# Reordered first mixer and token-major denominators in the last mixer of a two-layer hybrid decoder step

## Chip, cores and metric

One core of one Trainium2 chip runs the whole inference step in one launch. The metric is device time in microseconds (us). The kernel before took 1488.31 us, the median of three runs (1488.25 to 1488.41).

## What is computed

A prompt of 256 tokens and 8 sample sequences of 4 new tokens each (32 tokens) go through two decoder layers with shared weights, all in fp32, model width 1024. Each layer is a half-weighted SwiGLU, a mixer, and a half-weighted SwiGLU (width 2816), each with a norm before and after and a residual. The mixer of layer 0 (the "first mixer") has two branches beside each other: sparse attention and an RWKV-7 recurrence. The mixer of layer 1 (the "last mixer") has retention and an mLSTM.

Sparse attention: an indexer scores all keys for a query; the best 64 (prompt) or 256 (sample) keys are kept, and a softmax over 8 heads runs over those. The sample part reads its keys and values from a paged cache of 1024 past tokens:

```python
isc = einsum(relu(einsum(qi, ki)), wi)           # indexer
vals, sel = top_k(isc, topk)
p = softmax(where(valid, q @ kg, -inf)); out = p @ vg
```

RWKV-7, for each token: `S = S * w + (S a) b^T + v k^T`, `y = S r`, with `z = zb + (prev - zb) * mu` (the "mixing"), a decay `w` from a small product (the decay products), a rate `a` from another (the rate products), and keys normalised by their length over 64 dimensions: `kk = kk * rsqrt(max(sum(kk*kk), 1e-24))`. The kernel computes it in chunks of 64 tokens, through Gram products of scaled keys, rates and queries and the inverse of a triangular matrix.

mLSTM, for each head, with `A` the weighted scores, `C` and `n` the state, `m_j` a running maximum:

```python
num = einsum(A, v) + sc * (q C);  den = sum(A) + sc * (q . n)
h = num / maximum(abs(den), exp(-m_j))
```

## The kernel before

**Layout.** Activations lie feature-major: 128 features on the partitions, the 288 tokens (256 + 32) in the columns. Weights stream from HBM through a ring of four 1 MB slots; VectorE splits each into a high and a low part, and each product is made of three fp32r products (`three_products`, L189). The program (L2925) is a row of stages: SwiGLU, first mixer (`dsa_stage`, L1490), output projection, SwiGLU, SwiGLU, last mixer (`cd_stage`, L2163), output projection, SwiGLU. Each of the five engines has one instruction stream, written out by hand in order; engines wait for each other on counting semaphores (`wait_ge`). The eight PSUM banks are `B[0]` to `B[7]`.

**First mixer, attention side.** After the projection and the index scores, TensorE (`tensor`, L1643) loops over the eight heads of the prompt (L1753): scores of head h plus the mask, then the transposes of the weights of head h-1 (`probs_out`, L1712), then the values of head h-2 (`values`, L1722). `key_scores(g)` (L1733) multiplies the sample queries with the key pages of four sequences; it is called at the end of heads 2 and 7 (L1768). It waits for all pages of its sequences and raises `kv_used` by 2 for each half, on which SyncE asks for further pages (L1608 to L1617). VectorE (L1944) does for each head the maximum, a reciprocal and, from head 3 on, for every second head the copy of the values out of PSUM (`out`, L2009), and fills the time between with rounds of top-eight over the sample's index scores (`top_eight`, L2021); the tuple `ROUNDS` (L1461) says how many rounds are done before each head. Then it merges the four quarters of the sorted scores (`merge_quarters`, L2030), finds the threshold (before head 7) and makes the sample mask (`select`, L2061), and after it the copy of the last heads. ScalarE (L1848) does the exponentials, scales the weights of a head by `ri` (`norm`, L1896, its instruction is L1900) and copies the key scores out.

**Then, on TensorE** (L1774 to L1840), in this order: six products that spread the sample mask (L1781); `decay_products`; transposes of the weights of the first four sequences (`weights_transposed(0)`); their values over pages 0 to 3; `rate_products`; `weights_transposed(1)`; their values over pages 4 to 7 and the new tokens; `key_squares`; values of the other four sequences over pages 0 to 3; `key_norms`; the rest of those values; `value_products`; transposes of the heads; `chunk_products`.

**First mixer, recurrence side** (`recurrence`, L764). GpSimd issues eight loads of constants (`first_loads`), eight moves of index scores, the load of `wa2` (`lora_loads`, L830), then the mixing (`mixing`, L857, 27 operations in a row, which wait for all nine loads), three memsets (`zeros`), and later products. VectorE's `inputs` (L924) makes the key factors `f1`, the decays `e1`, `e2`, `e3`, waits for the key squares, takes their maximum, scales (`scaled`, L945), takes the reciprocal of the lengths (L959), multiplies the keys with the spread norms (L962), and makes the rates side `AR` and the keys side `BK`. ScalarE's `lora_out` (L1095) does the sigmoids of decays and rates, `decays` (L1105) the square of the keys, three exponentials (L1110 to L1113) and the square root of the key squares (L1115). `chunk_products` (L1242) transposes the keys side, then makes ten Gram products in banks 4 and 5 in turn (L1257, g counts them), five more (L1265) and five that multiply with the values (L1279); VectorE (`chunks`, L972) and ScalarE (L1135) take them out.

**Last mixer** (`cd_stage`). TensorE (L2607) makes the weighted scores `scT[:, 4+h]` (keys on the partitions, prompt queries in the columns) and `scs` (the sample's own). Then:
- squares of the retention output (`squares`, L2722) for its variance; four products that spread the row `gem` of a head over 128 partitions (L2736); transposes of the keys (L2741); `spread` (L2728) of the inverse deviations of heads 0 and 1;
- for two heads at a time (`hp`, L2749) the numerators in bank 2h, and with a matrix of ones as weights the denominators in bank 2h+1, spread over all partitions by that (`sides`, L2757 to L2772). The second pair waits until VectorE has used all four spreads (`var_used` 4, L2753);
- means, state products, squares of the mLSTM heads, and the output products.

VectorE (L2454 on): `reciprocal_rows(0)` (L2456), weighted keys `kws` (L2473), `normalised(h)` for heads 0 to 3 with `low_part(h-1)` between, then for each mLSTM head (L2486):

```python
ln(dve.scalar_tensor_tensor(hd[:, :], den, -1.0, emj[:, h], ALU.mult, ALU.max))
ln(dve.tensor_tensor(hd[:, :], den, hd[:, :], ALU.max))
ln(dve.reciprocal(hr[:, :], hd[:, :]))
dve.tensor_tensor(hN[:, 4 + h], num, hr[:, :], ALU.mult).then_inc(S["h_done"], 1)
```

each of 128 x 288. ScalarE (L2565 on): the square root `deviation(0)`, four exponentials `emj` of 128 x 288, the four gates (L2574), eight masked copies of `kws` into `KB` (L2578), `high_part(h)` of heads 0 to 3 (L2580), 32 scalings of the old state (L2590), one weight slot's high part, the squares of the mLSTM heads (L2599). `low_part(h)` on VectorE waits for `high_part(h)`.

## Time and profile before

| | |
|---|---|
| median of 3 runs | 1488.31 us (1488.25 to 1488.41) |
| the profiled execution, its own time | 1493.08 us |
| its span, first to last instruction | 1491.3 us |
| mean granted clock of TensorE | 0.961 |
| TensorE busy | 1423.1 us (95%) |
| VectorE busy | 1090.3 us (73%) |
| ScalarE busy | 326.3 us (22%) |
| GpSimd busy | 357.8 us (24%) |

The first mixer's stretch of the change lies between 380 and 600 us of the span, the last mixer's between 1160 and 1260 us. In the rows, PE is TensorE's matmuls, DVE is VectorE, ACT ScalarE, POOL GpSimd. A row of a timeline gives the start in us from the span's start, the time in us, engine, line, operation, output<-inputs and shapes, how often, and in brackets the idle time before it with what ended it. A granted clock of 1.00 is 2.4 GHz, of 0.50 is 1.2 GHz.

### The profile page before, as it was taken

How to read it: one execution, taken by the hardware profiler on the slowest of the kernel's cores; microseconds unless marked ns; L12 is line 12 of the kernel's file. 1: busy time of each engine (PE TensorE's matmuls, PEld its weight loads, DVE VectorE, ACT ScalarE, POOL GpSimd, SP SyncE). 2: the span in 40 equal slices, each digit the busy share in tenths (PEclk: the TensorE clock that was granted, in tenths of full speed). 3: DMA queues.
4: the chain of work that ended last, by engine and by line, in shares of the span. 5: the costliest groups of instructions: out<-in, count | busy, mean ns of one | idle time of the engine just before them, and what ended most of it. 6: DMA issues, size and time to landing. Idle time of an engine off the chain costs nothing.

```text
span 1491.3 us, 28287 instructions
## 1 busy us (share of the span) xinstructions
PE 1423.1 (95%) x11458; PEld 1299.8 (87%) x11458; DVE 1090.3 (73%) x1392; ACT 326.3 (22%) x650; POOL 357.8 (24%) x304
## 2 busy tenths in 40 slices
PE   6999999999878998899999999999999999999997
PEld 6999999995433797899999999999996669999997
DVE  7977677667876647788768597769577577787764
ACT  3111102004334332321111221110202362211110
POOL 2533112000630021253321243321200002443310
PEclk9999999999987988999999999999999679999998
DMA  8443542655867102544426344445161315444142
GB/s 312 143 168 113 198 149 100 221 198 187 293 218 272 60 4 95 213 170 169 169 93 237 117 175 169 141 138 209 69 226 59 141 37 207 153 159 161 66 157 89
DMA packets 62698, 233.14 MB, mean 156 GB/s; under 512 B 9003, under 2 KB 18544, under 8 KB 45580
## 3 DMA queue, kind: packets, MB, share of 16 engines
q1 hardware_dynamic: 50426, 224.56, 42.1%
q10 hardware_dynamic: 11554, 6.37, 1.5%
q8 instruction: 69, 1.13, 0.3%
q0 software_dynamic: 624, 0.87, 0.2%
q14 instruction: 25, 0.20, 0.0%
HBM read 225.54 MB, written 6.10 MB: 155 GB/s over the span
## 4 chain that ended last, share of the span: by engine, by line
PE 49%; DVE 5%; POOL 2%; ACT 1%; DMA 1%; issue 1%; POOLq 0%; DVEq 0%; SPq 0%
PE psum L191 15%; PE psum L193 15%; PE psum L192 14%; DVE x L393 1%; DVE pair_hi L177 1%; DMA ring<-in_w_gu 1%; DVE ring_r L186 1%; DVE hidden_hi L389 1%; DVE rstd L297 1%; POOL hidden L305 0%; POOL hidden L307 0%; PE psum L351 0%; PE psum L2725 0%; PE psum L2656 0%; DMA ring<-in_w_cd 0%
## 5 line engine op out<-in xcount | busy, mean ns | idle before, releaser
L191 PE MATMUL psum<-x_hi_r,pair_hi 128*128 128x288 f32 x1736 | 516.5, 298 | 5.7 <-DVE up L598 2.7
L193 PE MATMUL psum<-x_hi_r,ring_r 128*128 128x288 f32 x1736 | 515.2, 297 | 0.0
L192 PE MATMUL psum<-x_lo_r,pair_hi 128*128 128x288 f32 x1608 | 474.8, 295 | 0.0
L186 DVE TENSOR_TENSOR ring_r<-ring,pair_hi 128x2048 fp32r<-128x2048 f32 (+1 forms) x127 | 340.6, 2682 | 4.3
L191 PEld LDWEIGHTS psum<-x_hi_r,pair_hi 128*128 128x128 f32 x1736 | 329.0, 190 | 8.4 <-issue 7.9
L193 PEld LDWEIGHTS psum<-x_hi_r,ring_r 128*128 128x128 f32 x1736 | 328.5, 189 | 0.0
L192 PEld LDWEIGHTS psum<-x_lo_r,pair_hi 128*128 128x128 f32 x1608 | 303.4, 189 | 0.3
L191 PE MATMUL psum<-hidden_hi_r,down_hi 128*128 128x288 f32 x704 | 208.4, 296 | 0.0
L192 PE MATMUL psum<-hidden_r,down_hi 128*128 128x288 f32 x704 | 207.7, 295 | 0.0
L193 PE MATMUL psum<-hidden_hi_r,down_r 128*128 128x288 f32 x704 | 207.0, 294 | 0.0
L177 DVE CAST pair_hi<-ring 128x2048 fp32r<-128x2048 f32 (+1 forms) x126 | 161.8, 1284 | 11.9 <-DMA ring<-in_w_gu 10.7
L656 POOL TENSOR_TENSOR hidden<-silu,up 128x288 f32 x88 | 126.6, 1438 | 123.8 <-ACT silu L582 122.1
L193 PEld LDWEIGHTS psum<-hidden_hi_r,down_r 128*128 128x128 f32 x704 | 132.6, 188 | 0.0
L192 PEld LDWEIGHTS psum<-hidden_r,down_hi 128*128 128x128 f32 x704 | 132.1, 188 | 0.0
L191 PEld LDWEIGHTS psum<-hidden_hi_r,down_hi 128*128 128x128 f32 x704 | 131.9, 187 | 0.0
L582 ACT ACTIVATE silu<-gate 128x288 f32<-128x288 f32 x88 | 39.2, 445 | 404.8 <-DVE gate L597 404.8
L186 POOL TENSOR_TENSOR hidden_r<-hidden,hidden_hi_r x88 | 74.3, 844 | 204.3 <-DVE hidden_hi_r L177 204.3
L186 DVE TENSOR_TENSOR down_r<-down,down_hi 128x1408 fp32r<-128x1408 f32 x64 | 116.6, 1822 | 2.2
L597 DVE TENSOR_TENSOR gate<-psum,rstd 128x288 f32<-128x288 f32 x88 | 40.0, 455 | 85.8 <-PE psum L193 85.4
L177 DVE CAST down_hi<-down 128x1408 fp32r<-128x1408 f32 x64 | 61.2, 956 | 49.8 <-PE psum L193 26.8
L664 POOL TENSOR_TENSOR ysq<-ysq,y 128x288 f32<-128x288 f32 x24 | 28.1, 1170 | 183.6 <-ACT y L588 183.6
L588 ACT ACTIVATE y<-psum 128x288 f32<-128x288 f32 x32 | 13.2, 413 | 249.2 <-PE psum L193 249.2
(544 smaller groups left out, 1889.8 us busy)
## 6 DMA issues: line engine op xcount, KB each, us to landing
ring<-in_w_gu SPq DMA_DIRECT2D x88, 1024.0 KB, 4.9
down<-in_w_down SPq DMA_DIRECT2D x64, 704.0 KB, 4.4
ring<-in_w_ab SPq DMA_DIRECT2D x18, 1024.0 KB, 5.2
ring<-in_w_cd SPq DMA_DIRECT2D x12, 1024.0 KB, 6.1
ring<-in_cache_k SPq DMA_DIRECT2D x32, 256.0 KB, 4.8
index_keys<-in_cache_k SPq DMA_DIRECT2D x32, 256.0 KB, 5.2
index_keys<-in_cache_i ACTq DMA_DIRECT2D x64, 64.0 KB, 2.7
eight_pages_ds<-in_cache_v SPq DMA_DIRECT2D x16, 256.0 KB, 5.3
```

The source lines that it names most:

```text
L177: return dve.tensor_copy(hi, a)
L186: return eng.tensor_tensor(lo, a, hi.bitcast(F32), ALU.subtract)
L191: pe.matmul(out, w_hi, x_hi, start=start, stop=False)
L192: pe.matmul(out, w_hi, x_lo, start=False, stop=False)
L193: return pe.matmul(out, w_lo, x_hi, start=False, stop=stop)
L297: c.link(dve, "dve", dve.reciprocal(c.rstd[:, :], self.sd[:, :]))
L389: dve.tensor_tensor(self.t[:, n0:n1], self.yg[:, n0:n1], r, ALU.mult).then_inc(c.chain["dve"], 1)
L393: dve.tensor_tensor(c.x[:, n0:n1], c.x[:, n0:n1], self.t[:, n0:n1], ALU.add).then_inc(c.x_new, n1 - n0)
L582: act.activation(silu[:, b], gate[:, b], ACT.Silu).then_inc(silu_done, 1)
L597: dve.tensor_tensor(gate[:, b], c.banks[bank][:, 0:NT], c.rstd[:, :], ALU.mult).then_inc(gate_scaled, 1)
L656: pool.tensor_tensor(h, silu[:, b], up[:, b], ALU.mult).then_inc(c.hidden_raw, 1)
L664: pool.tensor_tensor(ysq[:, :], ysq[:, :], y2[:, n % 2], ALU.add).then_inc(ysq_added, 1)
```

## The change

In the first mixer:
- `mixing` waits for the first eight loads only; it issues the load of `wa2` itself.
- `ROUNDS`: 26 instead of 23 top-eight rounds are done before head 3 and 28 instead of 27 before head 4; the total is the same.
- `key_scores(1)` is called in head 7 before `probs_out(6)` and `values(5)`.
- On TensorE `decay_products` moves behind `weights_transposed(0)`, `key_squares` ahead of the last three steps of the first sequences' values, `key_norms` ahead of the other sequences' values.
- On ScalarE the square of the keys moves between the decay and the rate sigmoids, and the square root ahead of the three exponentials; on VectorE the reciprocal of the lengths moves ahead of the scaled products.
- The Gram products use banks 4 to 7 in turn instead of 4 and 5. The third waits until the attention output has been copied out (L2117). VectorE and ScalarE take them out of these banks (`g % 4` for `g % 2` in L979, L985 and L1135, and in the products L1265 and L1279, too).

In the last mixer:
- The denominators are no longer made over 128 partitions x 288 columns for each head. `gem` is transposed (tokens on the partitions, 4 heads in the columns, three blocks of tokens: 12 columns), ScalarE takes its exponential there, and TensorE makes the sums of the scores with the scores as weights and a column of ones as the moving side, also in 12 columns. VectorE makes the floor, the size and the reciprocal of it on 128 x 8 and 32 x 4 elements, ahead of `reciprocal_rows(0)`.
- `share_spread(h)` spreads the reciprocals of a head back over 128 partitions and 288 columns with three products against the identity. ScalarE copies them to SBUF (`shares`): heads 0 and 1 ahead of the copies into `KB`, heads 2 and 3 behind these and ahead of `high_part(0)`.
- VectorE multiplies numerator and share, one operation for each head.

The diff, cut to its core:

```diff
@@ -856,7 +856,8 @@
-        pool.wait_ge(S["mix_loaded"], 16 * 9)
+        pool.wait_ge(S["mix_loaded"], 16 * 8)
+        lora_loads(pool)
         pool.wait_ge(S["shift_ready"], 1)
...
@@ -951,12 +952,12 @@
+        dve.wait_ge(S["root_done"], 1)
+        dve.reciprocal(rows8, rows8).then_inc(S["inverse_done"], 1)
         dve.wait_ge(S["w_done"], 3)
...
         scaled(lambda q: 1 - q, k)
-        dve.wait_ge(S["root_done"], 1)
-        dve.reciprocal(rows8, rows8).then_inc(S["inverse_done"], 1)
         for h in range(HP):
...
@@ -1098,21 +1099,20 @@
             act.activation(e1[:, h], early[h][:, 0:NT], ACT.Sigmoid, bias=w0[:, h:h + 1]).then_inc(S["lora_out"], 1)
+        act.wait_ge(S["kk_sq"], HP)
+        act.activation(f2[:, :, :], f1[:, :, :], ACT.Square).then_inc(S["ld_done"], 1)
         for h in range(HP):
...
-        act.wait_ge(S["kk_sq"], HP)
-        act.activation(f2[:, :, :], f1[:, :, :], ACT.Square).then_inc(S["ld_done"], 1)
-        act.wait_ge(S["kk_max"], 1)
+        act.wait_ge(S["kk_max"], 2)
+        act.activation(rows8, rows8, ACT.Sqrt).then_inc(S["root_done"], 1)
         act.activation(e3, e3, ACT.Exp).then_inc(S["w_done"], 1)
...
         act.activation(e2, e2, ACT.Exp, scale=-1.0).then_inc(S["w_done"], 1)
-        act.wait_ge(S["kk_max"], 2)
-        act.activation(rows8, rows8, ACT.Sqrt).then_inc(S["root_done"], 1)
...
@@ -1251,32 +1252,34 @@
             for q in range(2):
-                if g >= 2:
-                    pe.wait_ge(S["dve_out"], g - 1)
+                if g == 2:
+                    pe.wait_ge(out.ymix_made, 1)
+                if g >= 4:
+                    pe.wait_ge(S["dve_out"], g - 3)
                 for h in range(HP):
-                    mm = pe.matmul(B[4 + g % 2][:, h * P:h * P + P], BK[half(q), h, c_].rearrange("p a l -> p (a l)"),
+                    mm = pe.matmul(B[4 + g % 4][:, h * P:h * P + P], BK[half(q), h, c_].rearrange("p a l -> p (a l)"),
                                    AR[half(q), :, h, c_ * L:c_ * L + L], start=True, stop=True)
...
...
@@ -1458,7 +1461,7 @@
 QW = KS + 8
-ROUNDS = (6, 10, 14, 23, 27, 31, 33, 33, 33)
+ROUNDS = (6, 10, 14, 26, 28, 31, 33, 33, 33)
 KEYS = PAST + NS
...
@@ -1634,7 +1637,6 @@
-            rk.lora_loads(pool)
             rk.mixing(pool)
...
@@ -1761,12 +1763,14 @@
                 mm.then_inc(S["sp_sum"], 1)
+                if h == 7:
+                    key_scores(1)
                 if h >= 1:
...
                     values(h - 2)
-                if h in (2, 7):
-                    key_scores(h // 4)
+                if h == 2:
+                    key_scores(0)
             probs_out(7)
...
@@ -1779,7 +1783,6 @@
                 pe.matmul(B[6 + n % 2][:, 0:w], bsel[:, g], iss[:, c0:c0 + w], start=True, stop=True).then_inc(S["mb_sum"], 1)
-            rk.decay_products(pe)
             pe.wait_ge(S["pt_out"], 8)
...
@@ -1818,20 +1821,23 @@
             weights_transposed(0)
+            rk.decay_products(pe)
             pe.wait_ge(S["st_out"], 3)
...
             weights_transposed(1)
-            sample_values(range(4), range(4, NPG + 1)).then_inc(S["kv_used"], 2)
+            sample_values(range(4), range(4, 6))
+            pe.wait_ge(S["st_out"], 5)
             rk.key_squares(pe)
+            sample_values(range(4), range(6, NPG + 1)).then_inc(S["kv_used"], 2)
             pe.wait_ge(S["st_out"], 6)
...
             pages_landed((4, 5))
+            rk.key_norms(pe)
             pe.wait_ge(kv_landed[4], 256)
             sample_values(range(4, 8), range(4))
-            rk.key_norms(pe)
             pe.wait_ge(kv_landed[5], 256)
...
@@ -2195,7 +2201,8 @@
         tmp = sb("tmp", [P, 2, NT])
-        hd, hr = tmp[:, 0], tmp[:, 1]
+        floor_t, size_t, share_t = (tmp[:, 0, 12 * j:12 * j + 12] for j in range(3))
+        both_sizes = ((P, slice(0, 8)), (NS, slice(8, 12)))
         qdec, qsc, qn = sb("qdec", [P, 2, NS]), sb("qsc", [P, 2, NS]), sb("qn", [P, 2, NS])
...
@@ -2451,6 +2457,21 @@
+            dve.wait_ge(S["emj_sum"], 2)
+            dve.wait_ge(S["emj_out"], 1)
+            for step in range(3):
+                for n, cols in both_sizes:
+                    den, size = B[1][0:n, cols], size_t[0:n, cols]
+                    if step == 0:
+                        last = dve.scalar_tensor_tensor(size, den, -1.0, floor_t[0:n, cols], ALU.mult, ALU.max)
+                    elif step == 1:
+                        last = dve.tensor_tensor(size, den, size, ALU.max)
+                    else:
+                        last = dve.reciprocal(share_t[0:n, cols], size)
+                if step < 2:
+                    ln(last)
+            last.then_inc(S["emj_out"], 1)
+
             def reciprocal_rows(i):
...
@@ -2485,12 +2506,8 @@
                 dve.wait_ge(S["num_sum"], h + 1)
-                dve.wait_ge(S["emj_out"], 4)
-                num, den = B[2 * h][:, 0:NT], B[2 * h + 1][:, 0:NT]
-                ln(dve.scalar_tensor_tensor(hd[:, :], den, -1.0, emj[:, h], ALU.mult, ALU.max))
-                ln(dve.tensor_tensor(hd[:, :], den, hd[:, :], ALU.max))
-                ln(dve.reciprocal(hr[:, :], hd[:, :]))
-                dve.tensor_tensor(hN[:, 4 + h], num, hr[:, :], ALU.mult).then_inc(S["h_done"], 1)
+                dve.wait_ge(S["emj_out"], 3 + h)
+                dve.tensor_tensor(hN[:, 4 + h], B[2 * h][:, 0:NT], cacc[:, h], ALU.mult).then_inc(S["h_done"], 1)
...
@@ -2566,16 +2583,26 @@
+            act.wait_ge(S["emj_sum"], 1)
+            for n, cols in both_sizes:
+                last = act.activation(floor_t[0:n, cols], B[0][0:n, cols], ACT.Exp, scale=-1.0)
+            last.then_inc(S["emj_out"], 1)
             deviation(0, 6)
-            for h in range(4):
-                act.wait_ge(S["emj_sum"], h + 1)
-                act.activation(emj[:, h], B[h][:, 0:NT], ACT.Exp, scale=-1.0).then_inc(S["emj_out"], 1)
+
+            def shares(*heads):
+                for h in heads:
+                    act.wait_ge(S["emj_sum"], 3 + h)
+                    act.activation(cacc[:, h], B[2 * (h % 2) + 1][:, 0:NT], ACT.Copy).then_inc(S["emj_out"], 1)
+
             for h in range(4):
                 act.activation(ymix[:, 4 + h], OG[:, h], ACT.Sigmoid).then_inc(S["gates_done"], 1)
+            shares(0, 1)
             act.wait_ge(S["kd_out"], 1)
...
                 act.activation(KB[:, :, b], kws[0:NS, 2].rearrange("p (h d) -> p h d", h=4), ACT.Copy, scale=bm[:, b:b + 1]).then_inc(S["kb_done"], 1)
+
+            shares(2, 3)
...
@@ -2730,11 +2757,22 @@
             pe.wait_ge(S["qsc_done"], 1)
+            pe.wait_ge(S["yc_done"], 4)
+            for i, (t0, n) in enumerate(TOK):
+                mm = pe.matmul(B[0][0:n, 4 * i:4 * i + 4], gem[:, t0:t0 + n], c.ident[0:4, 0:4], start=True, stop=True)
+            mm.then_inc(S["emj_sum"], 1)
             squares(range(4), B[6][0:8, 0:NT])
+            pe.wait_ge(S["a_done"], 4)
             for h in range(4):
-                pe.wait_ge(S["yc_done"], h + 1)
-                pe.matmul(B[h][:, 0:NT], sel[:, h], gem_rows, start=True, stop=True).then_inc(S["emj_sum"], 1)
-            pe.wait_ge(S["a_done"], 4)
+                one = c.ones[:, 0:1]
+                pe.matmul(B[1][:, h:h + 1], scT[:, 4 + h, 0:P], one, start=True, stop=True)
+                pe.matmul(B[1][:, 4 + h:5 + h], scT[:, 4 + h, P:TP], one, start=True, stop=False)
+                pe.matmul(B[1][:, 4 + h:5 + h], scT[:, 4 + h, TP:ST_COLS], one, start=False, stop=True)
+            for h in range(4):
+                if h % 2 == 0:
+                    pe.matmul(B[1][0:NS, 8 + h:10 + h], qn[:, h // 2], c.half_ones[:, 0:P:64], start=True, stop=False)
+                mm = pe.matmul(B[1][0:NS, 8 + h:9 + h], scs[:, 4 + h], c.ones[0:NS, 0:1], start=False, stop=h % 2 == 1)
+            mm.then_inc(S["emj_sum"], 1)
             for i, (t0, n) in enumerate(TOK):
...
@@ -2745,31 +2783,41 @@
             pe.wait_ge(S["c_loaded"], 32)
-            pe.wait_ge(S["emj_out"], 4)
+            pe.wait_ge(S["emj_out"], 1)
+
+            def share_spread(h):
+                for i, (t0, n) in enumerate(TOK):
+                    mm = pe.matmul(B[2 * (h % 2) + 1][:, t0:t0 + n], share_t[0:n, 4 * i + h:4 * i + h + 1].to_broadcast([n, P]), c.ident[0:n, 0:n],
+                                   start=True, stop=True, **sg_)
+                mm.then_inc(S["emj_sum"], 1)
+
             for hp in range(2):
...
                 if hp:
+                    for h in two:
+                        pe.wait_ge(S["emj_out"], 1 + h)
+                        share_spread(h)
                     pe.wait_ge(S["kd_out"], 1)
                     pe.wait_ge(S["var_used"], 4)
-                sides = []
                 for h in two:
                     v_ = vd[:, :, h * P:h * P + P]
-                    sides += [(h, 2 * h, v_[:, 0], v_[:, 1], v_[0:NS, 2]), (h, 2 * h + 1, c.ones[:, :], c.ones[:, :], c.ones[0:NS, :])]
-                for h, bn, l0, l1, l2 in sides:
-                    pe.matmul(B[bn][:, 0:TP], l0, scT[:, 4 + h, 0:TP], start=True, stop=False, **sg_)
-                    pe.matmul(B[bn][:, P:TP], l1, scT[:, 4 + h, TP:ST_COLS], start=False, stop=True, **sg_)
+                    pe.matmul(B[2 * h][:, 0:TP], v_[:, 0], scT[:, 4 + h, 0:TP], start=True, stop=False, **sg_)
+                    pe.matmul(B[2 * h][:, P:TP], v_[:, 1], scT[:, 4 + h, TP:ST_COLS], start=False, stop=True, **sg_)
                 if hp == 0:
...
                         spread(h, 6 + h % 2)
-                for h, bn, l0, l1, l2 in sides:
-                    pe.matmul(B[bn][:, TP:NT], l2, scs[:, 4 + h], start=False, stop=False, **sg_)
+                    pe.wait_ge(S["emj_out"], 2)
+                    share_spread(0)
+                    share_spread(1)
+                for h in two:
+                    pe.matmul(B[2 * h][:, TP:NT], vd[0:NS, 2, h * P:h * P + P], scs[:, 4 + h], start=False, stop=False, **sg_)
                 for b in range(NB):
...
                     for h in two:
-                        pe.matmul(B[2 * h][:, o:o + TS], c0t[half(h % 2), b, hp], qsc[half(h % 2), hp, b * TS:b * TS + TS], start=False, stop=True, **sg_)
-                for h in two:
-                    pe.matmul(B[2 * h + 1][:, TP:NT], c.ones[half(h % 2), :], qn[half(h % 2), hp], start=False, stop=True, **sg_).then_inc(S["num_sum"], 1)
+                        mm = pe.matmul(B[2 * h][:, o:o + TS], c0t[half(h % 2), b, hp], qsc[half(h % 2), hp, b * TS:b * TS + TS], start=False, stop=True, **sg_)
+                        if b == NB - 1:
+                            mm.then_inc(S["num_sum"], 1)
...
@@ -2781,12 +2829,14 @@
             mean(4, 0)
+            pe.wait_ge(S["emj_out"], 5)
             mean(5, 1)
...
             mean(6, 4)
+            pe.wait_ge(S["emj_out"], 6)
             pe.matmul(B[3][0:NB, 0:256], bm[:, :], kws[0:NS, 2], start=True, stop=True)
```

## Rows read from the trace of the kernel before

**Rows 1.** The page: the granted clock in 40 equal slices of the span.

```profile
PEclk9999999999987988999999999999999679999998
```

**Rows 2.** TensorE's waits, 200 to 620 us (total, times, longest).

```profile
PE psum L1719 <- ACT x_hi L1900: 14.2, 6, 7.7
PE psum L1216 <- DVE shared_ds L959: 3.3, 1, 3.3
...
PE psum L1257 <- DVE down L979: 0.8, 4, 0.2
```

**Rows 3.** TensorE in order of time, first mixer (start, us, what).

```profile
394.05 0.84 PE L1748 MATMUL psum<-ring,shared_ds 128*32 128x512 f32 x2
...
401.15 0.48 PE L1748 MATMUL psum<-z,shared_ds 128*32 128x32 f32 x32
...
420.76 1.13 PE L1762 MATMUL psum<-z,ident 128*128 128x256 f32 x4
429.63 1.11 PE L1719 MATMUL psum<-ident,x_hi 128*128 128x128 f32 x4 [7.73 <-ACT x_hi L1900]
...
432.57 1.07 PE L1748 MATMUL psum<-ring,shared_ds 128*32 128x512 f32 x2
...
443.80 2.35 PE L1781 MATMUL psum<-shared_ds,bsel 32*128 32x512 f32 x6
...
449.73 4.17 PE L1196 MATMUL psum<-z,cmask 64*128 64x288 f32 x8 [0.75 <-DVE down L2094]
453.83 2.18 PE L1794 MATMUL psum<-ident,down 128*128 128x128 f32 x9
457.39 1.03 PE L1811 MATMUL psum<-down,x_lo 128*32 128x512 f32 x1 [1.38 <-DMA ring<-in_cache_v]
```

**Rows 4.** VectorE in order of time, first mixer.

```profile
403.79 0.69 DVE L2001 TENSOR_REDUCE mx_ds<-psum 128x2 f32<-128x512 f32 x1 [2.08 <-PE psum L1762]
...
434.54 0.40 DVE L2011 COPY ymix<-psum 128x256 f32<-128x256 f32 x1
...
440.64 0.18 DVE L2068 TENSOR_TENSOR shared_ds<-shared_ds,nmask 32x32 f32<-32x32 f32 x1
...
478.16 1.94 DVE L959 RECIPROCAL shared_ds<-shared_ds 8x288 f32<-8x288 f32 x1
...
487.61 2.86 DVE L949 TENSOR_TENSOR ring<-shared_ds,z 64x1024 f32<-64x1024 f32 x4
```

**Rows 5.** Two windows: busy time by engine, then clock, DMA share, GB/s.

```profile
425.00:425.50 0.50, 0.00 (x0) 0.00 (x0) 0.47 (x3) 0.00 (x0) 0.00 (x0) 0.74 0.06 25
...
479.50:480.00 0.50, 0.00 (x0) 0.00 (x0) 0.50 (x1) 0.00 (x0) 0.00 (x0) 0.85 0.21 71
```

**Rows 6.** GpSimd in order of time, first mixer.

```profile
394.81 1.03 POOL L868 TENSOR_TENSOR shared_ds<-z 128x510 f32<-128x510 f32 x1 [5.66 <-DMA cmask<-in_wa]
```

**Rows 7.** ScalarE in order of time, first mixer.

```profile
470.03 1.16 ACT L1110 ACTIVATE z<-z 128x1152 f32<-128x1152 f32 x1
```

**Rows 8.** TensorE in order of time, first mixer, later.

```profile
491.74 2.21 PE L1228 MATMUL psum<-z 128*128 128x288 f32 x8
```

**Rows 9.** TensorE in order of time, last mixer.

```profile
1188.32 4.01 PE L2725 MATMUL psum<-z,head_cols_cm 128*8 128x288 f32 x8
...
1204.12 1.19 PE L2759 MATMUL psum<-down,vtok 128*128 128x256 f32 x2 [0.83 <-DVE x_lo L2460]
...
1212.68 0.39 PE L2772 MATMUL psum<-qn_cm,ones 64*128 64x32 f32 x4
...
1214.43 3.52 PE L2787 MATMUL psum<-kws_cm,vtok 128*128 128x64 f32 x16
```

**Rows 10.** ScalarE in order of time, last mixer.

```profile
1192.88 1.28 ACT L2572 ACT_TABLE_LOAD   x1
...
1198.15 3.28 ACT L2578 ACTIVATE VB_cm<-kws_cm,bm_cm 32x256 f32<-32x256 f32 x8
```

**Rows 11.** VectorE in order of time, last mixer.

```profile
1192.96 1.94 DVE L2456 RECIPROCAL negM_cm<-negM_cm 8x288 f32<-8x288 f32 x1 [4.03 <-ACT negM_cm L2567]
```

20 lines of the change are left out of this document (10 added, 10 removed).

## Prediction

> **What bounds the kernel now.** I read the page first [rows 1]: over the span of 1491.3 us the granted clock of TensorE is full except around the two mixers (slices 10 to 15 and 31 to 33). Everything else is dense matmul work that the change leaves alone, so the question is how long the two mixers hold TensorE up. Next came the list of TensorE's waits in the first mixer [rows 2]: one line, L1719 waiting for a ScalarE scaling, holds 14.2 us, its longest single wait 7.7 us; the key norms (L1216) wait 3.3 us for a reciprocal; the Gram products (L1257) wait 0.8 us in four short waits for VectorE. Then the engines in order of time. In [rows 3] the reader is to see TensorE stop at about 421.9, when head 7's scores are out, stand until 429.63 and only then multiply the second set of keys (432.57 to 441.30, 8.7 us); the first set took 7.5 us (394.05 to 401.56). In [rows 4] VectorE is the reason: it is nearly full from 403.79 to 440.82, where the sample mask is ready. TensorE's mask products begin at 443.80, 3.0 us after that, because the key scores and the last heads end late. In the last mixer [rows 9 to 11] TensorE is nearly unbroken; its second half of numerators starts at 1204.12 after a wait of only 0.8 us, released by a chain of ScalarE (a table load, exponentials, another table load, gates, eight copies to 1201.43) and VectorE.
>
> **The yardstick.** The profiled execution took 1493.08 us (span 1491.3 and 1.8 us around it), the median of the runs shown is 1488.31. I sum in the profiled execution and carry the difference over to the median. This measurement can tell about 0.2% (3 us) from no change.
>
> **First mixer, part by part.**
> 1. GpSimd's mixing waited 5.66 us for one constant load [rows 6]. It now waits for the eight earlier ones and issues that load itself (about 0.6 us of issue); I take 3.5 us earlier. Nobody waits for the mixing before 440, so this is worth nothing directly; by overlap it slows fewer of VectorE's merge steps.
> 2. Three top-eight rounds of 1.0 us move into head 2, where VectorE idled 2.08 us (the row at 403.79) [rows 4]. Head 3 comes 1.0 us later, head 5 and the merge 1.3 us earlier; with the earlier mixing I take 2 us at the merge's end.
> 3. The second key scores go ahead of head 6's transposes. They can't start at 421: all their pages must have landed, and DMA traffic is only gone by about 425 (a share of 0.06) [rows 5]. So 425 and 7.5 us if the clock holds. But TensorE has then stood for 4 us, and in the trace the clock fell to 1.2 GHz at 425.3, after 3.5 us without work [rows 5]. With 3.4 us at half clock the scores take 9.2 us: 434.2. Behind them are now head 6's transposes and values (1.6 us), and behind those the copy L2011, which ran at 434.54 [rows 4] and precedes the selection on VectorE: it starts at 435.8 instead, and 6.3 us later (434.54 to 440.82) the mask is ready at 442.1. The mask products start there, 1.7 us before 443.80. Bounds: clock full throughout 440.5 (3.3 us won); half clock for 6.8 us 443.8 (nothing won).
> 4. The decay products (4.17 us) now come behind the first weight transposes (2.18 us), which wait for the softmax. They no longer fill that time [rows 3]: with the softmax 1.0 us earlier, transposes 452.7 to 454.9, decay products to 459.1, so the sample values start at 459.1, 1.7 us later than 457.39, although their own wait of 1.38 us for pages is gone (those pages are asked for 7 us earlier).
> 5. Key squares move up by three page steps (2.7 us): their result is ready about 1 us earlier, at 472.8. The square root now goes ahead of the exponentials, so that the reciprocal (1.94 us, at 478.16 before) runs at 473.4 to 475.3, 4.8 us earlier, and the norms don't wait 3.3 us any more. The price: the exponentials start at 474.7 instead of 470.03 [rows 7], with 3.5 us of work end at 478.2 (473.4 before), and the scaled products wait for them. They take 4.1 us (482.3), the four norm products 1.9 without the waits between them, and then 1.4, 1.4 and 2.9 us: 489.9, against 490.47 before (487.61 and 2.86) [rows 4]. The last of this chain gains only 0.6 us.
> 6. TensorE does the norms at 475.4 to 477.6, four values steps to 481.0, and then needs the last pages. These are asked for when kv_used reaches 11, which is now behind the key squares: 3.5 us later than at 471.57. Traffic ended at 480 [rows 5], so about 483.3; 4.6 us of values, plus 1.7 for a clock drop after the wait: 489.5, against 491.74 for the value products [rows 8]. Won: 2.2 us; bounds 0 and 6.
> 7. Four banks instead of two for the Gram products: the waits of 0.8 us in L1257 go [rows 2]. Won: 0.8 us; bounds 0.5 and 1.3. The new wait of group 2 for ymix_made is covered, as those sixteen copies end while the first two groups run.
> Sum for the first mixer: 3.0 us won; bounds 0 and 8.
>
> **Last mixer.** Removed: four denominators over 288 columns for both halves and their floors on TensorE, four exponentials with a table load on ScalarE, and 11.6 us of VectorE (four times 0.46, 0.46, 1.95). Most of the VectorE work lay beside TensorE's. Added on TensorE: three transposes of the floors, ahead of the squares; 12 + 6 denominators of one or two columns; twelve spreads of 128 or 32 columns. A product of one column costs its weight load. In [rows 9] sixteen products with 128 x 128 weights and 64 columns (L2787) take 3.5 us at half clock, 0.21 each; at full clock half, 0.10. An fp32 product is two instructions, so 24 of them cost 2.5 or 5 us, the narrow ones 0.8.
> The Trainium skill (TensorE: Matmul & The Clock Gate, LDWEIGHTS) says that a weight load costs columns over 1.2 ns, whatever the rows: an estimate of 107 ns for each of these, 2.6 us. By that the block would not grow at half clock; by L2787 it does.
> Chain, from 1188.4 [rows 9]: transposes 1.1, squares 4.0 (1193.5), denominators 3.3: 1196.8. VectorE has the new block ahead of reciprocal_rows(0), so it waits for these: six small operations 1.0, the reciprocal 1.94 ends at 1199.8 against 1194.9 [rows 11], 4.9 us late. Then spreads 1.5; numerators 2.0; spreads of heads 2 and 3 1.3; the new share spreads 1.6: 1206.2. ScalarE has a table load and the exponentials less, but its copies of the shares stand ahead of the eight copies L2578: these start at 1206.7 instead of 1198.15 [rows 10], end at 1209.9, then two more share copies, and the high parts at 1210.7 against 1201.34. The second half, 1204.12 before, starts 2.8 us later: 1213.4, 9.3 us late. It is shorter by the ones side (3.7 of its 9.0 us, 1204.12 to 1213.07): done at 1218.7, 5.6 us late. Behind it stood 14.2 us of TensorE work, 10 of them at half clock (the row at 1214.43 is one of these) [rows 9]; all at full clock it would be 9. I take 11.5, as a run of tiny products ends this half too: 2.9 us late. Bounds: all at full clock 1.5 us won; all at half clock 8 us lost.
> The Trainium skill (ScalarE: Activation LUTs, What ACT_TABLE_LOAD costs) puts a switch at about 2.66 us with a drain; in [rows 10] the load is 1.28 us and the next exponential follows 1.29 us after its start. By the page the chain would win 1.4 us more on ScalarE, which waits for TensorE there anyway.
>
> **Sum.** 3.0 won and 2.9 lost: 0.1 us won, 1493.0 in the profiled execution, 1488.2 at the median.
>
> **Rivals.**
> - Faster: the clock holds where I let it fall. The mask is ready at 440.5 and the last pages don't stall TensorE: 7 us won in the first mixer; the last mixer neutral. For it: waits of 1.4 us did not move the clock. Against it: 3.5 us did. 4 to 9 us won, about 1482.5.
> - Slower: ScalarE's order in the last mixer decides. The eight copies stand behind the shares of heads 0 and 1, the high parts behind those of 2 and 3, and all behind the one-column block at half clock (6 us instead of 3.3). The second half then starts 12 us late or more and the mixer loses 7; with 2.5 won in the first, about 1492.8. It decides once the second half starts after 1215.
> - It doesn't do what it says: the key scores wait for their pages as long as they did for the softmax (start after 428), nothing is won before the norms, 1 to 2 us in all. Sum then about 1490.
> - The VectorE work removed was on the path after all (four heads of it stand between the numerators and the means): then the last mixer wins 2 us, and the whole 5, about 1483.5.
>
> **How the numbers follow.** No change as summed: 0.38. Clock holds 0.25, denominators pay 0.12: together 0.37 faster. ScalarE's order 0.2; the pages 0.05, mostly within 0.2%. So faster 0.37, same 0.42, slower 0.21. The range takes the first mixer from 0 to 7 won and the last from 1.5 won to 6 lost, with the far corners left out: 1481.5 to 1493.5.
>
> **What would show it.** The key scores start at 424.5 to 425.5 and the copy L2011 of head 5 after 434.5; mask products at 440.5 to 444. Decay products behind the first transposes, no page wait there; inverse before 476; value products at 486 to 492. In the last mixer VectorE's first reciprocal of rows at 1197 or later (times less the first mixer's gain), L2578 after the share copies, and the second numerators 8 to 10 us later and 3.7 us shorter. I am wrong if the clock stays full from 420 to 445, if ScalarE's copies don't wait for the spreads, or if the stretch from 1213 to 1231 loses its half-clock part.

## The result, and the profile after

The changed kernel took 1494.45 us (median of 6 runs, 1492.17 to 1496.13) against 1488.36 us before (6 runs, 1487.88 to 1490.81): a ratio of 1.0056, 95% interval 1.003 to 1.0081. By the medians it is 6.1 us slower, beyond what noise explains and outside my range. (The ratio is not the quotient of the two medians, which is 1.0041 here; in the experiments below the two differ by up to 0.0016.) The profiled execution of the changed kernel does not show this: it took 1492.95 us with a span of 1491.1, the one of before 1493.08 and 1491.3. So two things are to be settled: which effects cancel between these two traces, and why the medians show a difference that the traces do not.

The page of the changed kernel, its span and the rows of engine shares and clock [rows 1]:

```profile
span 1491.1 us, 28337 instructions
...
PE 1417.0 (95%) x11484; PEld 1296.1 (87%) x11484; DVE 1077.7 (72%) x1386; ACT 326.3 (22%) x652; POOL 358.1 (24%) x304
...
PEclk9999999999986999999999999999999779999998
```

TensorE in the first mixer, in order of time (start, duration, engine, line, operands, count; the wait ahead and its releaser in brackets) [rows 3]:

```profile
427.34 1.07 PE L1750 MATMUL psum<-ring,shared_ds 128*32 128x512 f32 x2 [7.28 <-DMA index_keys<-in_cache_k]
...
445.06 3.34 PE L1785 MATMUL psum<-shared_ds,bsel 32*128 32x512 f32 x6 [3.50 <-DVE shared_ds L2074]
448.98 4.04 PE L1785 MATMUL psum<-shared_ds,bsel 32*128 32x512 f32 x6 [0.58 <-DVE down L2100]
457.46 2.16 PE L1797 MATMUL psum<-ident,down 128*128 128x128 f32 x9 [4.43 <-DVE down L2110]
459.54 4.20 PE L1196 MATMUL psum<-z,cmask 64*128 64x288 f32 x8
463.67 1.06 PE L1814 MATMUL psum<-down,x_lo 128*32 128x512 f32 x1
...
478.78 3.04 PE L1216 MATMUL psum<-shared_ds,x_hi 8*128 8x288 f32 x8 [0.44 <-DVE shared_ds L956]
...
492.22 2.21 PE L1228 MATMUL psum<-z 128*128 128x288 f32 x8
...
501.81 6.14 PE L1260 MATMUL psum<-ring 64*128 64x128 f32 x80
```

VectorE there [rows 4]:

```profile
438.71 0.42 DVE L2017 COPY ymix<-psum 128x256 f32<-128x256 f32 x1 [6.81 <-PE psum L1732]
...
444.83 0.18 DVE L2074 TENSOR_TENSOR shared_ds<-shared_ds,nmask 32x32 f32<-32x32 f32 x1
...
476.69 1.94 DVE L956 RECIPROCAL shared_ds<-shared_ds 8x288 f32<-8x288 f32 x1 [0.51 <-ACT shared_ds L1111]
```

The second key scores start at 427.34, not 425: they stand 7.28 us for the last page of keys. The wait for the softmax (7.73 us) has become a wait for a transfer. Half clock holds their first 5 us, and head 5's copy, which stands ahead of the selection on VectorE, comes at 438.71 (434.54 before), so the mask is ready at 445.01 instead of 440.82. The mask products start 1.3 us later than before instead of 1.7 us earlier, and run longer. TensorE then stands 4.43 us for the softmax, because the decay products no longer fill that time, and the sample values start at 463.67 instead of 457.39. The other half of the reordering gives this back: the reciprocal runs at 476.69, the norms wait 0.44 instead of 3.27 us, and the value products start at 492.22, 0.5 us late. All the reordering together is worth about nothing here. The Gram products are where the gain is. By form, the products and VectorE's masking of them, in the kernel before and then in the changed one (busy time, mean ns, idle ahead):

```profile
L1257 PE MATMUL psum<-ring 64*128 64x128 f32 x80 | 8.7, 285 | 0.8 <-DVE down L979 0.8
...
L979 DVE TENSOR_TENSOR down<-psum,x_hi 128x512 f32<-128x512 f32 x10 | 6.4, 686 | 3.4 <-PE psum L1257 3.4
```

```profile
L1260 PE MATMUL psum<-ring 64*128 64x128 f32 x80 | 6.1, 285 | 0.0
L980 DVE TENSOR_TENSOR down<-psum,x_hi 128x512 f32<-128x512 f32 x10 | 6.1, 681 | 0.8 <-PE psum L1260 0.8
```

Eighty products of the same 285 ns keep TensorE busy 8.7 us in two banks and 6.1 us in four. In [rows 2] I read only the idle time, 0.8 us. The rest of the wait stood inside the busy time: products overlap when they follow without a break, and a stop shorter than the tail of the last product shows as lost overlap, not as idle time. VectorE shows it better: 3.4 us idle between its ten operations, 0.8 after. From the start of the Gram products to the start of the stage L1328 (L1331 after) it was 43.9 us, and is 39.0. Of these 4.9 us, 3.6 lie in the Gram products themselves (501.34 to 511.03 before, 501.81 to 507.89 after) and the rest in the products behind them, which go through the four banks too.

TensorE in the last mixer [rows 9]:

```profile
1182.49 3.46 PE L2752 MATMUL psum<-z,head_cols_cm 128*8 128x288 f32 x8
...
1188.65 0.36 PE L2770 MATMUL psum<-ones,down 128*128 128x1 f32 x2
...
1192.47 2.29 PE L2757 MATMUL psum<-negM_cm,head_rows_cm 128*128 128x288 f32 x4 [1.45 <-DVE negM_cm L2477]
...
1202.09 2.31 PE L2790 MATMUL psum<-ident,tmp_cm 128*128 128x128 f32 x12
1207.53 1.19 PE L2804 MATMUL psum<-down,vtok 128*128 128x256 f32 x2 [3.13 <-DVE x_lo L2481]
...
1212.80 1.33 PE L2824 MATMUL psum<-x_hi,ones 128*128 128x288 f32 x4
1213.92 3.52 PE L2836 MATMUL psum<-kws_cm,vtok 128*128 128x64 f32 x16
...
1229.74 1.21 PE L2757 MATMUL psum<-g_cm,head_rows_cm 128*128 128x288 f32 x4 [0.68 <-DVE g_cm L2477]
```

ScalarE and VectorE there [rows 10, 11]:

```profile
1199.87 0.41 ACT L2595 ACTIVATE cacc_cm<-psum 128x288 f32<-128x288 f32 x1 [0.56 <-PE psum L2790]
1200.17 3.28 ACT L2603 ACTIVATE VB_cm<-kws_cm,bm_cm 32x256 f32<-32x256 f32 x8
...
1204.44 0.41 ACT L2595 ACTIVATE cacc_cm<-psum 128x288 f32<-128x288 f32 x1 [0.69 <-PE psum L2790]
1204.74 0.77 ACT L181 ACTIVATE x_hi_r<-ymix 128x288 fp32r<-128x288 f32 x2
```

```profile
1190.51 1.91 DVE L2477 RECIPROCAL negM_cm<-negM_cm 8x288 f32<-8x288 f32 x1
...
1205.21 0.46 DVE L186 TENSOR_TENSOR ymix_r<-ymix,x_hi_r 128x288 fp32r<-128x288 f32 x1 [9.37 <-ACT x_hi_r L181]
```

Here the chain is the one that I had worked out: VectorE's first reciprocal waits for the block of one-column products, the key copies stand behind the first shares (1200.17), the high parts behind all shares (1204.74), VectorE stands 9.37 us for them, and TensorE 3.13 us ahead of the second numerators.

Starts on TensorE set side by side (us of each trace; "dense" is the first product of the dense stage that follows a mixer, "carries" the transpose just ahead of the squares):

| start of | before | after |
|---|---|---|
| Gram products | 501.34 | 501.81 |
| stage behind them (L1328) | 545.23 | 540.78 |
| dense stage | 578.77 | 573.01 |
| carries, last mixer | 1188.19 | 1181.69 |
| first spread | 1195.42 | 1192.47 |
| second numerators | 1204.12 | 1207.53 |
| first mean | 1213.01 | 1212.80 |
| dense stage | 1230.78 | 1230.57 |

First mixer: 5.8 us won (0.5 lost to the Gram products, 4.9 won by them, 1.3 won behind them, where the granted clock was 0.95 instead of 0.85). Last mixer, from the carries on: 42.6 us became 48.9, 6.3 lost. With 0.7 us in the dense stage the traces cancel to the 0.2 us of their spans.

### The profile page after: what moved, and what is told of

It reads as the page before. It is cut to its first block, busy times and chain, and to the rows that moved or that the text cites. A ratio compares the mean times of both kernels' runs of the same rounds, so it can differ in the third digit from the quotient of the medians.

```text
span 1491.1 us, 28337 instructions
## 1 busy us (share of the span) xinstructions
PE 1417.0 (95%) x11484; PEld 1296.1 (87%) x11484; DVE 1077.7 (72%) x1386; ACT 326.3 (22%) x652; POOL 358.1 (24%) x304
## 4 chain that ended last, share of the span: by engine, by line
PE 51%; DVE 5%; POOL 2%; DMA 1%; issue 1%; ACT 1%; DVEq 0%; POOLq 0%; SPq 0%
PE psum L191 15%; PE psum L193 15%; PE psum L192 15%; DVE x L393 1%; DMA ring<-in_w_gu 1%; DVE hidden_hi L389 1%; DVE rstd L297 1%; DVE pair_hi L177 1%; POOL hidden L305 0%; POOL hidden L307 0%; PE psum L351 0%; DVE ring_r L186 0%; DMA ring<-in_w_cd 0%; PE psum L2752 0%; PE psum L2757 0%
## 5 line engine op out<-in xcount | busy, mean ns | idle before, releaser
L177 DVE CAST down_hi<-down 128x1408 fp32r<-128x1408 f32 x64 | 61.5, 961 | 48.9 <-PE psum L193 30.3
```

The source lines that it names most:

```text
L177: return dve.tensor_copy(hi, a)
```

## The experiments

Each ran against the kernel before on the same chip; the chips differ between some of the experiments. Times below are medians, and microseconds won or lost are differences of medians; the ratio has its 95% interval.

**Which part, and is the trace of before typical.** The first is the kernel before again; the second has every hunk of the diff up to the value products, none of the last mixer's; the third the reverse. The fourth has only the banks: this, the same `% 4` wherever the results are read and in the products behind, with their waits, and one more wait on TensorE ahead of `chunk_products` that the change has too (`lora_out`, three times HP).

```diff
-                if g >= 2:
-                    pe.wait_ge(S["dve_out"], g - 1)
+                if g == 2:
+                    pe.wait_ge(out.ymix_made, 1)
+                if g >= 4:
+                    pe.wait_ge(S["dve_out"], g - 3)
...
-                    mm = pe.matmul(B[4 + g % 2][:, h * P:h * P + P], BK[half(q), h, c_].rearrange("p a l -> p (a l)"),
+                    mm = pe.matmul(B[4 + g % 4][:, h * P:h * P + P], BK[half(q), h, c_].rearrange("p a l -> p (a l)"),
```

> The kernel before, unchanged. Its profiled execution took 1493.08 us against a median of 1488.31, the changed kernel's 1492.95 against 1494.45, so the two traces show no difference where the medians show 6 us. Theory A: the profiled execution of before was an unlucky one, 4.7 us above the median; a second profile of the same kernel then comes out near 1488 to 1490, and its trace shows where 4 us differ (the granted clock around the first mixer is my guess). Theory B: recording adds 4 to 5 us to any execution; then this one too takes about 1493 beside a median of 1488. Ratio 1.000 either way.

> All edits of the first mixer, none of the last. By the two traces the dense work behind the first mixer starts at 573.0 instead of 578.8. Theory A (the traces' account): 5 to 6 us won, ratio 0.996. Theory B (the medians' account): the gain is there only against an unlucky execution of before; ratio 1.000, within 1.5 us. My prediction had 3.0 us won, 0.998.

> All edits of the last mixer, none of the first. By the two traces the stretch from the copy of the carries (1188.4 before, 1181.9 after) to the first output product (1230.8, 1230.6) became 6.3 us longer. Theory A: 6 to 6.5 us lost, ratio 1.0042, and the second numerators wait about 3 us for the low parts. My prediction had 2.9 us lost, 1.002. Rival: it loses less, 0 to 2 us, since with the first mixer as before the clock around the last mixer falls elsewhere.

> The first mixer's order as before, the Gram products in four banks instead of two, nothing else. In the traces the five pairs of Gram groups take 6.1 us instead of 9.7, and the chain to the inverse starts 4.5 us earlier, while the value products start 0.5 us later: so all of the first mixer's gain would be the banks. Theory A: 4 to 5.5 us won, ratio 0.9965, and the new order of key scores, norms and mixing is worth nothing or costs up to 1 us. Rival (my prediction): the banks are worth 0.8 us, ratio 0.9995, and the reordering carries the rest.

Measured: before again 1.0025 (0.9998 to 1.0052); first mixer alone 0.9988 (0.9964 to 1.0012), which by itself does not part theory A from B; last mixer alone 1.0099 (1.007 to 1.0128), 12.7 us slower, twice what was expected; banks alone 0.9961 (0.9935 to 0.9987), 6.7 us faster. The second trace of before took 1485.41 us, 7.7 us less than the first with the same instructions: it is 1.8 us ahead at the Gram products, 2.2 at the carries and 6.3 behind the last mixer, where the stretch from the first mean to the spread of head 4 took 14.25 us instead of 16.94. That stretch in the first trace of before and in the second (length, busy time of TensorE, its weight loads, VectorE, ScalarE and GpSimd, granted clock, DMA share, GB/s):

```profile
1213.00:1229.95 16.95, 16.27 (x49) 8.18 (x47) 14.28 (x19) 5.41 (x9) 0.00 (x0) 0.70 0.19 70
```

```profile
1209.38:1223.63 14.25, 11.86 (x46) 5.55 (x47) 14.04 (x19) 6.84 (x14) 0.00 (x0) 1.00 0.24 83
```

At full clock TensorE needs 4.4 us less, but the stretch gets only 2.7 us shorter, because VectorE is then busy for 14.0 of its 14.25 us. So the first trace was of one of the kernel's slowest executions (theory A; recording itself adds nothing, as this one lies below its kernel's median). From the start of the Gram products to the start of the stage L1328 it is 43.3 to 43.9 us in the three traces with two banks and 38.3 to 39.0 in all that have four: 4.4 to 5.6 us, against 0.8 in my sum, and as much as the whole first mixer. The reordering adds nothing to it. From the carries to the dense stage it is 51.9 us with the last mixer alone, 9.3 more than in the first trace of before. That stretch took 42.6 us in the first trace of before and 38.5 in the second, so by traces the changed kernel's 48.9 us are a loss of 6.3 us or of 10.4, as one takes the one or the other.

**What in the last mixer.** The changed kernel with one edit, on ScalarE:

```diff
+            high_part(0)
+            high_part(1)
             shares(0, 1)
+            high_part(2)
+            high_part(3)
+            shares(2, 3)
             act.wait_ge(S["kd_out"], 1)
...
-            shares(2, 3)
...
-            for h in range(4):
-                high_part(h)
```

and with a second one, on VectorE, the block of shares behind the reciprocal (later also alone):

```diff
-            dve.wait_ge(S["emj_sum"], 2)
-            dve.wait_ge(S["emj_out"], 1)
...
-            last.then_inc(S["emj_out"], 1)
...
             reciprocal_rows(0)
+            dve.wait_ge(S["emj_sum"], 2)
+            dve.wait_ge(S["emj_out"], 1)
...
+            last.then_inc(S["emj_out"], 1)
```

> The changed kernel with ScalarE's order in the last mixer altered: high parts 0 and 1, shares 0 and 1, high parts 2 and 3, shares 2 and 3, and only then the eight key copies. In the changed kernel TensorE stands 3.1 us before the second numerators (1204.4 to 1207.5), waiting for a spread that VectorE took late behind the low parts, which waited for the high parts behind the key copies. Theory A (ScalarE's order is one of the terms): the wait goes, 3.1 us won against the changed kernel, about 1491 where that took 1494.5, and the stretch from the copy of the carries to the first output product is 45.8 us instead of 48.9. Rival (TensorE's own work on narrow products is the whole loss): the wait moves to another releaser, under 1 us won.

> As the run before it, and VectorE takes the reciprocal of the deviations ahead of the block of shares instead of behind it. The changed kernel waits 1.45 us for that reciprocal ahead of the first spreads. Theory A: 1.4 us more is won, stretch 44.4 us, about 1489.5, so that some 2 us over before remain, which are TensorE's own added products. Rival: the spreads come earlier but the shares later, so the wait moves to the share spreads and nothing more is won.

> The changed kernel with VectorE's reciprocal of deviations ahead of the shares, ScalarE's order as in the change. With both orders mended the mean clock was 0.9645, with ScalarE's alone 0.9602. Theory A (the wait ahead of the first spreads is what lowers the clock): the mean clock is 0.964 here too, the wait of 3.1 us ahead of the second numerators stays, and the time is 4 to 6 us below the changed kernel. Theory B (the difference was chance, or needs both): mean clock 0.959 to 0.961, at most 2 us below the changed kernel.

ScalarE's order: 1.0031 (1.0005 to 1.0058), 1489.3 us. Its trace has no wait ahead of the second numerators any more, and the carries-to-dense stretch is 45.5 us instead of 48.9, 3.4 won, as theory A had it. The second spreads end and the numerators start:

```profile
1201.52 2.59 PE L2792 MATMUL psum<-ident,tmp_cm 128*128 128x128 f32 x12
1204.04 1.22 PE L2806 MATMUL psum<-down,vtok 128*128 128x256 f32 x2
```

Both orders: 0.9996 (0.9972 to 1.002), 1485.3 us. VectorE's alone: 1.0004 (0.9983 to 1.0025), 1487.1 us against 1494.2 for the changed kernel in the same set of runs. So VectorE's order is worth 4.1 us (between the two runs above) to 7.1, far more than the wait of 1.45 us. The traces do not show this in the mixer: its stretch is 46.0 us with both orders, 45.5 with ScalarE's alone, 49.4 with VectorE's alone. In both traces with VectorE's order the wait ahead of the first spread is gone, but TensorE ran at half clock elsewhere: through the whole block of one-column products with both orders, from the second numerators to the first mean with VectorE's alone (7.3 us instead of 5.3). Nor is the lead of these two traces at the carries (1177.33 and 1176.34, against 1181.1 to 1181.7 without that order) an effect of the edit, which lies behind the carries. Pairs of instructions (each pair a product in fp32) of the changed kernel and then of the kernel with both orders:

```profile
1187.31 0.36 PE L2770 MATMUL psum<-ones,down 128*128 128x1 f32 x2
1187.53 0.36 PE L2768 MATMUL psum<-ones,down 128*128 128x1 f32 x2
```

```profile
1183.12 0.57 PE L2771 MATMUL psum<-ones,down 128*128 128x1 f32 x2
1183.55 0.56 PE L2769 MATMUL psum<-ones,down 128*128 128x1 f32 x2
1183.97 0.56 PE L2770 MATMUL psum<-ones,down 128*128 128x1 f32 x2
```

From one start to the next it is 0.22 us at full clock and 0.43 at half, 0.11 and 0.21 for each instruction of one column, so the block costs 3.8 and 6.2 us. The Trainium skill (TensorE: Matmul & The Clock Gate, LDWEIGHTS) puts a weight load at columns over 1.2 ns, by which an estimate for 128 columns is 107 ns. The rows at full clock agree with it (0.11 us); those at half clock take twice that.

**What in the first mixer.** Banks plus the order of the norms; banks plus the order of the key scores (and the new rounds); all edits of the first mixer but with this line put back:

```diff
+            rk.decay_products(pe)
             pe.wait_ge(S["pt_out"], 8)
...
             weights_transposed(0)
-            rk.decay_products(pe)
```

> The kernel before with the four banks and the new order of key squares, square root, reciprocal and key norms; key scores, decay products and mixing as before. The norms waited 3.3 us for the reciprocal at 480.25. Theory A: that wait goes without the price of the key scores, the first sample values stay at 458.0, the norms run at about 475 and the Gram products start 2 to 4 us earlier than with the banks alone (501.8): 3 us better than the banks alone. Rival: the last pages and the exponentials, both later now, set the value products, so they come no earlier than 491 and it equals the banks alone.

> The kernel before with the four banks, the second key scores ahead of head 6's transposes and the new rounds; decay products, norms and mixing as before. Theory A (what the trace shows): the scores wait for pages until about 427.3, run 4 us of their time at half clock, the copy of head 5 waits for them and the mask is ready 3 to 4 us later than before (440.8); but the decay products now fill TensorE again, so the sample values start within 2 us of 458.0. Equal to the banks alone or up to 2 us slower. Rival (the change's own idea, my first step 3): with the wait of 7.7 us used, the mask comes 1.5 us earlier and 1 to 2 us are won.

> All edits of the first mixer but one: the decay products stay ahead of the first weight transposes, as before. In the run with all edits the sample values started at 463.1 against 458.0 with the banks alone, and with the scores moved but the decay products not at 459.2. Theory A (the decay products' place is the term): they fill the 4.4 us in which TensorE stands for the softmax, the sample values start at 459.2, the norms and the Gram products come 4 us earlier than with all edits (501.2), at about 497. Rival (the place is worth nothing, the chain of exponentials and reciprocal sets the norms): the sample values come earlier, but the Gram products within 1 us of 501.2.

| start of | banks | + norms | + scores | all | all, decays back |
|---|---|---|---|---|---|
| mask products | 444.12 | 444.25 | 442.78 | 443.81 | 443.33 |
| sample values | 458.00 | 458.26 | 459.24 | 463.12 | 459.50 |
| norms | 480.74 | 472.10 | 481.28 | 479.03 | 473.93 |
| Gram products | 501.76 | 495.13 | 501.96 | 501.19 | 497.17 |
| ratio | 0.9961 | 0.9972 | 0.9986 | 0.9988 | 0.9930 |
| interval | 0.9935-0.9987 | 0.9950-0.9995 | 0.9962-1.0011 | 0.9964-1.0012 | 0.9906-0.9953 |

The order of the norms wins 6.6 us at the Gram products in this pair of traces, more than I had given it. The scores' order brings the mask 1.3 us forward but the sample values 1.2 us back, and nothing at the end: the page wait took the place of the softmax wait. That is the outcome of theory A, though the mask was ready only 1.9 us later than before (442.7), not 3 to 4. The decay products' place costs 3.6 us at the sample values and 4.0 us at the Gram products in this pair of traces (501.19 against 497.17, forecast 497): in front of the transposes they fill a wait, behind them they lengthen it. One pair sizes this roughly, since the Gram products start anywhere from 498.4 to 501.8 in the six traces with all edits of the first mixer.

```profile
447.66 4.04 PE L1785 MATMUL psum<-shared_ds,bsel 32*128 32x512 f32 x6 [0.58 <-DVE down L2100]
452.59 4.18 PE L1196 MATMUL psum<-z,cmask 64*128 64x288 f32 x8 [0.88 <-DVE down L2100]
456.70 2.18 PE L1798 MATMUL psum<-ident,down 128*128 128x128 f32 x9
459.50 1.06 PE L1815 MATMUL psum<-down,x_lo 128*32 128x512 f32 x1 [0.62 <-ACT x_lo L1935]
```

Between the mask products and the sample values TensorE stands only 0.88 and 0.62 us here (0.75 and 1.38 in [rows 3]), where the changed kernel stands 4.43 us and does 4.2 us of decay products after that. With that one line put back, the first mixer alone has the lowest median of all runs, 1477.95 us, well below both kernels compared here. By the intervals it can't be told from banks and norms without the rest.

**Does it hold, and do mended denominators pay.** The banks again, banks and norms again, and these with the last mixer's new denominators in both mended orders.

> The banks alone once more, to set beside the next run on one chip. Its first trace has the Gram products at 501.8 and a span of 1484.8 us at a granted clock of 0.962, though its median was 1478.7. Theory A (executions of one kernel differ by the granted clock, and a trace taken in a slow one overstates the kernel): this one lies on the same line, about 1480 at 0.966, and where it is faster the difference sits in stretches at half clock. Ratio 0.996.

> The banks and the order of the norms once more. By its first trace the norms' order alone brings the Gram products from 501.8 to 495.1, by the medians nothing (1480.5 against 1478.7 for the banks alone, in different calls). Theory A (the 6.6 us are real, the medians' noise hides them): ratio 0.992 to 0.994, 4 to 7 us below the run before it. Theory B (the clock gives it back: less waiting in the first mixer, but more half clock behind it, 16.7 us in the output stage against 9.9): within 2 us of the run before it, although its Gram products start at 495 again.

> Banks, order of the norms, and the last mixer's new denominators with both orders mended (high parts ahead of the key copies on ScalarE, reciprocal of deviations ahead of the shares on VectorE). Theory A (TensorE's own added products remain as a loss): the stretch from the copy of the carries to the first output product is 45 to 46 us against 41.9 in the run before it, and the whole 2 to 4 us slower than that. Rival (mended, the denominators pay, as TensorE has 3.7 us less to do with the second numerators and VectorE 11 us less): equal or faster than the run before it.

Banks 0.9961 (0.994 to 0.9982), 1480.9 us; norms as well 0.9940 (0.9912 to 0.9968), 1479.6; denominators as well 0.9975 (0.9953 to 0.9996), 1482.8. In these traces the norms bring the Gram products from 499.60 to 496.38, 3.2 us, half of the first pair; by the medians they are worth 1.3 us here, and minus 1.8 between the first two runs of these kernels, which were on different chips. So the medians alone settle neither theory: a gain of 3 to 7 us in the traces, of which they confirm none. (The table below, which takes the clock into account, has the norms 1.9 us ahead in both pairs, with an error of 0.5 for the two together: a gain, but smaller than either trace shows.) The denominators, mended, still cost 3.2 us; their stretch takes 46.2 us against 42.5.

**The clock.** What stayed open was why medians and traces part.

> The changed kernel, unchanged, on the chip of the other runs. Theory A (work plus clock): against the line of the kernel before (1488.8 us at a granted clock of 0.963, 1.22 us less for each 0.001 more) it lies 0 to 1 us higher at equal clock, and its mean clock is 0.004 to 0.006 below that of before (0.965), which is the rest of the 5 to 6 us; ratio 1.003 to 1.006. Theory B (the two traces are right, the medians of the other chip are not): ratio 1.000, mean clock as before.

The changed kernel again: 1494.23 us, 1.0061 (1.0036 to 1.0086), and its trace has the same waits, 5.7 us for the pages, 1.5 and 3.1 in the last mixer. Each run lists the mean granted clock of its span. Over 110 executions of the kernel before it goes from 0.961 to 0.974 and the time from 1493.0 to 1475.4 us; a straight line through them (1488.8 us at 0.963, 1.20 us less for each 0.001 more) leaves a scatter of 1.4 us. Within the other kernels, taken together, the slope is 1.11 us, so the line may be used for them too; over 0.0066, the largest distance from the clock of before in the table, the two slopes differ by 0.6 us. Set against that line, each kernel splits into what it costs at equal clock and the clock it gets:

| kernel | runs | at equal clock, us | mean clock | its clock's part, us |
|---|---|---|---|---|
| before | 110 | 0 | 0.9654 | 0 |
| before again | 12 | +0.3 ± 0.3 | 0.9652 | +0.3 |
| changed (first chip) | 6 | +0.8 ± 0.4 | 0.9592 | +7.5 |
| changed again | 9 | +0.7 ± 0.6 | 0.9588 | +8.0 |
| first mixer alone | 12 | -5.4 ± 0.5 | 0.9636 | +2.2 |
| last mixer alone | 6 | +4.2 ± 0.4 | 0.9595 | +7.1 |
| banks alone, twice | 24 | -4.8, -4.2 ± 0.6 | 0.9670, 0.9650 | -1.9, +0.5 |
| banks, key scores | 12 | -4.9 ± 0.4 | 0.9638 | +1.9 |
| banks, norms, twice | 20 | -6.7, -6.0 ± 0.5 | 0.9651, 0.9659 | +0.4, -0.5 |
| all but decays | 6 | -6.9 ± 1.2 | 0.9663 | -1.1 |
| changed, ScalarE's order | 12 | -1.8 ± 0.5 | 0.9602 | +6.2 |
| changed, VectorE's order | 12 | -0.8 ± 0.6 | 0.9639 | +1.8 |
| changed, both | 11 | -2.7 ± 0.5 | 0.9645 | +1.1 |
| banks, norms, denominators mended | 12 | -4.7 ± 0.4 | 0.9637 | +2.0 |

(Two executions far off, of 2715 and 7128 us, are left out. ± is one standard error of the mean; the last column is the distance of the mean clock from 0.9654 times 1.20 us. These are means: the mean of before is 1485.8 us, 1.7 below its median, so that the two parts of a kernel add up to more than its difference of medians.) At equal clock the changed kernel costs what the two traces said, nothing much: the first mixer alone wins 5.4 us, near the 5.8 of the changed kernel's trace, the last mixer alone loses 4.2, and the changed kernel comes out at +0.7 or +0.8. The rest, 7 to 8 us, is that its executions get a lower clock, and the last mixer alone brings that (0.9595). Theory A of this run holds, with the clock a little further down (0.0066) than the 0.004 to 0.006 expected. With VectorE's order mended the clock is 0.964 in all three kernels that have it, without it 0.959 to 0.960 in all that have the new denominators. Each of the two pairs that differ in nothing else shows it, 0.0043 and 0.0051, each with an error of 0.0011. At equal clock that order is worth only 0.9 and 1.4 us (errors of 0.7 and 0.9), about the wait that it removes. That the order of one block on VectorE raises the clock is shown; by what way is not, since the one trace of each kernel shows the half clock in other places. The Trainium skill (TensorE: Matmul & The Clock Gate, Part 1) calls the point at which the clock rises run-variable for one and the same kernel. The two traces of before agree: their second key scores begin at 432.57 and 432.66 and reach full clock near 435.4 and 433.3.

## Why the prediction was wrong, step by step

- The first mixer, steps 1 to 6 (2.2 us won): the Gram products start at 498.4 to 501.8 in the six traces with all edits, at 499.6 to 501.8 in the five with the old order, so it is worth 0 to 1 us. Steps 1 and 2 have no run of their own. Step 3 was right about the pages in four of the six (424.8 to 425.7; 427.2 and 427.3 in the others). The clock fell in five of them, but 1.4 to 4.8 us after TensorE had stopped and not always after 3.5; in the sixth, where TensorE stood 2.4 us, it stayed full. The mask products started at 440.2 to 445.1, around my 442.1 and in three traces at or past my bound of 443.8. Step 4 had the sign and not the size: the sample values are 1.9 to 6.3 us later than 457.39 in the six traces, where I had 1.7, and the decay products' place alone is 3.6 of that in the pair of traces above. Step 5 was right in kind and too small: reciprocal 4.8 us ahead of that of before by my sum, and in the traces with the norms' order alone the norms 8.6 and 4.5 us earlier. Step 6 had TensorE stand 2.3 us for the last pages; it stood 0 to 1.4 us, and the value products start at 488.8 to 492.2, around my 489.5.
- Step 7, the banks, is the term most mis-sized in the first mixer: 0.8 us (bounds 0.5 and 1.3), measured 4.9. I read the idle time of the row instead of its busy time against its count.
- The last mixer, up to the second numerators: 9.3 us late by my chain, 9.9 measured (25.8 us from the carries instead of 15.9); shorter by 3.7, measured 3.6. This part held, each start on the chain within 1 us.
- The step that failed there is the next: I let 2.7 of the 14.2 us behind come back at full clock. Nothing came back: from the first mean to the spread of head 4 it is 16.94 us before and after, and 16.9 to 17.7 in every other trace with the new denominators. (The 14.2 us stop short of the last state products at 1227.23, which run before and after alike.) So 6.3 us lost instead of 2.9. My bound of all at full clock was too kind as well: I had 14.2 us shrink to 9, while the second trace of before, at full clock there, is 2.7 us shorter. In that kernel VectorE sets the pace then; with the new denominators VectorE has 5.6 us less to do there, and no trace shows what full clock would bring. My rival of ScalarE's order had 7 lost, close to the 6.3, but by luck: it wanted the one-column block at half clock (6 us) and the second half 12 us late, after 1215 on the scale of before. The block ran at full clock but for its start (3.8 us), and the second half stood at 1214.0, 9.9 late. That order is 3.4 of the 6.3 us, by experiment; what it leaves is a wait of 1.26 us ahead of the first spreads and TensorE's own added products.
- The yardstick failed last and cost most: this step alone puts the forecast outside its range. I carried a sum made in one execution to the median with a fixed 4.8 us, 1488.2, and 1494.45 was measured. That execution had a granted clock of 0.961, the lowest of the kernel before; all but one of the changed kernel's 15 runs lie at or below it (0.955 to 0.962). I counted the clock only where I saw it fall, and put the mean clock that the change gets at nothing; it is worth 7 to 8 us of the mean.

In the traces my sum (0.1 us won) and the measurement (0.2) agree, but that is luck: two errors cancel, 2.8 us too little won in the first mixer and 3.4 too little lost in the last. What stays open is how VectorE's order changes the clock.
